# Memory squares inside the up loop, a regrouped third feed-forward entrance, a norm read from its bank, and a shifted mixer weave

## The edit

Five things are done.

1. The memory's squares, before one run of 15 VectorE instructions between the first and second run of turns of the up loop, are made one tile in each of the first six turns, and the last two tiles behind those turns. This holds for both feed-forward layers of the first block.
2. At the third feed-forward's entrance, GpSimd adds up the squares and TensorE takes the column sums once (8 matmuls in place of 64), behind the products of the second panel. ScalarE makes the first panel's high part before the last square of the output product, and the second's after the root.
3. The norm ahead of the first mixer is spread into bank 7, which VectorE reads directly; ScalarE makes no copy of it. VectorE makes all eight scaled tiles and then all eight low parts.
4. In the mixer's weave nearly every attention matmul stands some blocks later; a head's `paired_out` moves into the next head's first panel.
5. In the last head of the second block's memory attention, ScalarE moves the turned probabilities before most of the rounded copies of the branches.

```diff
-            def memory_squares(loads):
-
-                dve.wait_ge(mem_loaded, 16 * loads)
-                mean_step(dve.tensor_tensor(ssum[:, 0:M], memh[:, 0, :], memh[:, 0, :], ALU.mult))
-                for k in range(1, KD):
-                    mean_step(dve.tensor_tensor(sc[:, k % 2, 0:M], memh[:, k, :], memh[:, k, :], ALU.mult))
-                    added = dve.tensor_tensor(ssum[:, 0:M], ssum[:, 0:M], sc[:, k % 2, 0:M], ALU.add)
-                    if k < KD - 1:
-                        mean_step(added)
-                added.then_inc(msums, 1)
+            def memory_square(k):
+
+                dve.wait_ge(msteps, n.at("msteps", 1))
+                dve.tensor_tensor(sc[:, 0, 0:M], tile(memh, k), tile(memh, k), ALU.mult).then_inc(msteps, 1)
+                dve.wait_ge(msteps, n.at("msteps", 2))
+                return dve.tensor_tensor(ssum[:, 0:M], ssum[:, 0:M], sc[:, 0, 0:M], ALU.add)
...
                 for turns, early in EARLY:
-                    if done and loads and turns == EARLY[1][0]:
-                        memory_squares(loads)
-                    with n.turns(dve, turns, FFN_UP) as i:
+                    first = loads and not done
+                    with n.turns(dve, turns, {**FFN_UP, "msteps": 2} if first else FFN_UP) as i:
...
+                            if first and u == 0:
+                                memory_square(i).then_inc(msteps, 1)
+                    if first:
+                        memory_square(turns).then_inc(msteps, 1)
+                        n.past({"msteps": 2})
+                        memory_square(turns + 1).then_inc(msums, 1)
+                        n.past({"msteps": 2})
...
             def branches_turn():
 
-                raw_high(0, lambda k: tile_columns(k))
+                raw_high(0)
                 raw_high(1)
+                n.past({name: ADD_Z[name] for name in ("squares", "sums", "cleared")})
+                norm_columns()
+                raw_low(0)
                 norm_spread()
-                raw_low(0)
                 raw_low(1)
...
             out_product(OUT_Z)
-            for u in range(2):
-                ffn_split(u, n.at("highs"))
+            clear_sum(1)
+            ffn_split(0, n.at("highs"))
+            ffn_split(1, n.at("highs"))
+            pool.wait_ge(cleared, n.at("cleared", 1))
+            for k in range(KD - 1):
+                add_square(k, k % 2)
...
-                for k in range(KD - 2, KD):
-                    square_of(k)
+                square_of(KD - 2)
+                if following:
+                    act.wait_ge(splits, n.at("splits", KD))
+                    act.wait_ge(loaded[0], 16 * n.at("loads0", 1 + KD // RING))
+                    act.wait_ge(products, n.at("products", KD - 1))
+                    act.activation(parts[0][:, 0, :, :], slot[0][:, :, :], ACT.Copy).then_inc(highs, 1)
+                square_of(KD - 1)
...
-            out_product(big8, dves, n.at("dve"), OUT_Z, z_square, freed=-2)
-            for u in range(2):
-                high_part(u, u, 0)
+            out_product(big8, dves, n.at("dve"), OUT_Z, z_square, freed=-2, following=True)
             column_root()
+            high_part(1, 1, 0)
             for k in range(KD):
                 act.wait_ge(xs, n.at("xs", k + 1))
                 raw_tile(k, G_PREF2)
-                tile_square(k, x[:, k, :])
+                square(k, k % 2, x[:, k, :])
...
             memory_pass(2)
-            norm_spread()
+            pe.wait_ge(roots, n.at("roots", 1))
+            emptied(7)
+            for t in range(TT):
+                mm = pe.transpose(bank[7][:, t * P:(t + 1) * P], root_ms[:, t:t + 1].to_broadcast([P, P]), ident)
+            mm.then_inc(spreads, 1)
...
-            next_highs(2, 5)
-            column_root()
+            next_highs(2, 4)
+            root_table()
+            next_highs(4, 5)
+            act.wait_ge(rcp, n.at("rcp", 1))
+            act.activation(root_ms[:, 0:4], ms[:, 0:4], ACT.Sqrt).then_inc(roots, 1)
...
-            norm(G_MIX)
...
+            for k in range(KD):
+                dve.scalar_tensor_tensor(h32[:, k, :], x[:, k, :], params[:, G_MIX + k:G_MIX + k + 1], bank[7][:, :],
+                                         ALU.mult, ALU.mult).then_inc(h32s, 1)
+            dve.wait_ge(h32s, n.at("h32s", KD))
+            dve.sem_inc(free[7], 1)
+            for k in range(KD):
+                dve.wait_ge(hhis, n.at("hhis", k + 1))
+                dve.tensor_tensor(hlo[:, k, :], h32[:, k, :], hhi[:, k, :].bitcast(F32), ALU.subtract).then_inc(hlos, 1)
...
                 else:
-                    dense(q, 0, 3)
+                    dense(q, 0, 5)
+                    paired_out(i - 1)
+                    dense(q, 5, 13)
                     column_sums(NORM_D[i - 1])
-                    dense(q, 3, 6)
+                    dense(q, 13, 15)
                     decayed_scores(i - 1, 0)
-                    dense(q, 6, 9)
+                    dense(q, 15, 17)
                     decayed_scores(i - 1, 1)
-                    dense(q, 9, 12)
+                    dense(q, 17, 20)
                     spread(NORM_D[i - 1])
...
-                    dense(k, 0, 4)
+                    dense(k, 3, 6)
                     column_sums(NORM_Q[i], halves)
-                    dense(k, 4, 10)
+                    dense(k, 6, 11)
                     spread(NORM_Q[i], 2)
...
-                dense(rk, 8, 11)
+                dense(rk, 8, 14)
                 turn_row(i, 0)
-                dense(rk, 11, 19)
+                dense(rk, 14, 20)
                 paired_scores(i, 3)
-                dense(rk, 19, 22)
+                dense(rk, 20, 24)
                 turn_row(i, 1)
-                dense(rk, 22, 24)
-                dense(rg, 0, 8)
+                dense(rg, 0, 10)
                 turn_row(i, 2)
-                dense(rg, 8, 18)
+                dense(rg, 10, 21)
                 turn_row(i, 3)
-                dense(rg, 18, 23)
-                paired_out(i)
-                dense(rg, 23, 24)
+                dense(rg, 21, 24)
+                if i == HEADS - 1:
+                    paired_out(i)
...
-                    for k in range(4):
+                    for k in range(2):
                         branch_high(k)
                 if h >= 1:
                     second_out(h - 1)
                 if h + 1 < HEADS:
                     second_query_tile(h + 1)
+                place_pair(h, 0)
                 if h == HEADS - 1:
-                    for k in range(4, 8):
+                    for k in range(2, 4):
                         branch_high(k)
-                place_pair(h, 0)
...
                 place_pair(h, 1)
-            for k in range(8, 12):
+            for k in range(4, 10):
                 branch_high(k)
+            merge_high(2, HEADS + 1, 2)
             second_out(HEADS - 1)
             n.past(MEM2)
             act.wait_ge(free[7], n.at("free7"))
-            merge_high(2, 1)
-            for k in range(12, 16):
+            for k in range(10, 16):
                 branch_high(k)
```

More of the change, by code:

```diff
@@ L86 @@
 OUT_Z = dict(products=8, splits=8, highs=8, hhis=KD, hlos=KD, free0=4, free1=4, squares=KD, sums=KD - 1)
-ADD_Z = dict(stats=1, free3=1, rcp=1, roots=1, spreads=1, dve=KD, xs=KD, squares=KD, taken=KD - 1)
+ADD_Z = dict(stats=1, free3=1, rcp=1, roots=1, spreads=1, dve=KD, xs=KD, squares=KD, sums=KD - 1, cleared=1)
 ADD_Z_LAST = dict(stats=1, free3=1, rcp=1, roots=1, spreads=1, dve=KD, xs=KD)
@@ L95 @@
 LATE = (0, 1, 2, 4, 5, 6)
-KV1 = dict(products=16, splits=16, highs=16, pieces=2, free0=2, free1=2, free2=2, free3=2, free4=1, free5=1, free6=1, free7=1, sqs=1, rcp=1, rinv=1,
+KV1 = dict(products=16, splits=16, highs=16, pieces=2, free0=2, free1=2, free2=2, free3=2, free4=1, free5=1, free6=1, free7=2, sqs=1, rcp=1, rinv=1,
            turned=1, dve=2)
@@ L369, in build @@
         silus = sem("gates_activated")
+        msteps = sem("memory_square_steps")
         gscaled = sem("gates_scaled_by_the_norm")
@@ L912, in memory_pass @@
                     if q == 0:
-                        emptied(at + t)
+                        emptied(at + t, 1 if at + t == 7 else 0)
                     out = bank[at + t][:, :].rearrange("p (a c) -> p a c", a=4)
@@ L1073, in _ @@
                 else:
-                    dense(q, 0, 3)
+                    dense(q, 0, 5)
+                    paired_out(i - 1)
+                    dense(q, 5, 13)
                     column_sums(NORM_D[i - 1])
-                    dense(q, 3, 6)
+                    dense(q, 13, 15)
                     decayed_scores(i - 1, 0)
-                    dense(q, 6, 9)
+                    dense(q, 15, 17)
                     decayed_scores(i - 1, 1)
-                    dense(q, 9, 12)
+                    dense(q, 17, 20)
                     spread(NORM_D[i - 1])
-                    dense(q, 12, 15)
+                    dense(q, 20, 22)
                     decayed_scores(i - 1, 2)
```

(44 more changed lines are left out.)

## The program it belongs to

```python
def first_block(x, mem, ...):
    x = x + 0.5 * swiglu(rms_norm(x, norm_ffn1), ffn1_w1, ffn1_w3, ffn1_w2)
    x = x + hybrid_mixer(rms_norm(x, norm_mix), w_in, ...)       # retention + differential attention, 4 heads each
    x = x + memory_attention(rms_norm(x, norm_mem_q), rms_norm(mem, norm_mem_kv), ...)
    x = x + 0.5 * swiglu(rms_norm(x, norm_ffn2), ffn2_w1, ffn2_w3, ffn2_w2)
    return rms_norm(x, norm_out)

def second_block(x, mem, ...):
    h = rmsnorm(x, g_pre_mix)
    ...
    y_mem = memory_xattn(q_mem, mem, g_mem, w_mem_kv)             # the last of three branches
    y = (gm[:, :, 0] * (y_nsa @ w_proj_nsa) + gm[:, :, 1] * (y_ml @ w_proj_ml)
         + gm[:, :, 2] * (y_mem @ w_proj_mem))
    x = x + rmsnorm(y @ w_out, g_post_mix)
    h = rmsnorm(x, g_pre_ffn)
    gate, up = split(h @ w_ffn_in)
    return x + rmsnorm((silu(gate) * up) @ w_ffn_down, g_post_ffn)
```

## Where the time went without the edit

| | |
|---|---|
| measured time, median of 3 | 2475.71 us |
| the profiled execution's own time | 2475.27 us |
| its span in the trace | 2473.4 us |
| TensorE (matmul) busy | 2365.0 us, 96% |
| VectorE busy | 875.4 us, 35% |
| ScalarE busy | 872.2 us, 35% |
| GpSimd busy | 1016.5 us, 41% |
| share of TensorE in the chain that ended last | 88% |
| VectorE L2685, both operands in SBUF, 128x512 | 2258 ns mean, 66 times |
| VectorE L2688, one operand in a bank, 128x512 | 688 ns mean, 66 times |

### Profiler output for the unedited kernel

How to read it: one execution, slowest core, us unless ns; L and a number is a source line. 1 busy time by engine, 2 the same in 40 slices (tenths; PEclk the granted TensorE clock), 3 DMA queues, 4 the chain that set the end, 5 groups by cost and what they waited for, 6 DMA issues and landing times.

```text
span 2473.4 us, 28358 instructions
## 1 busy us (share of the span) xinstructions
PE 2365.0 (96%) x10724; PEld 1854.0 (75%) x10724; DVE 875.4 (35%) x1473; ACT 872.2 (35%) x1551; POOL 1016.5 (41%) x502
## 2 busy tenths in 40 slices
PE   7999999999899999999999999999999998999997
PEld 6878887876676688788877655567778877788886
DVE  3343425033323223434131466744531122333411
ACT  4222335144424432223322345634542233222332
POOL 3434457722252354344442522142344443444444
PEclk9999999999899999999998999999999997999999
DMA  4323234322121123232340211021123231332232
GB/s 161 102 85 94 94 95 146 116 69 64 56 69 43 60 93 102 85 95 94 95 151 34 67 37 31 22 60 60 47 83 96 89 95 50 95 101 93 85 95 93
DMA packets 76444, 204.12 MB, mean 83 GB/s; under 512 B 7232, under 2 KB 26176, under 8 KB 75968
## 3 DMA queue, kind: packets, MB, share of 16 engines
q1 hardware_dynamic: 72832, 191.92, 24.8%
q10 hardware_dynamic: 3520, 10.97, 1.2%
HBM read 199.71 MB, written 2.10 MB: 82 GB/s over the span
## 4 chain that ended last, share of the span: by engine, by line
PE 88%; DVE 5%; ACT 4%; issue 1%; POOL 1%; DMA 0%; ACTq 0%; DVEq 0%; POOLq 0%
PE bank L712 15%; PE bank L713 15%; PE bank L719 15%; PE bank L984 5%; PE bank L1205 3%; PE bank L1813 3%; PE bank L1814 3%; PE bank L1818 3%; PE bank L1480 3%; PE bank L1616 2%; PE bank L1542 2%; PE bank L1569 2%; PE bank L1551 1%; PE bank L1496 1%; PE bank L1630 1%
## 5 line engine op out<-in xcount | busy, mean ns | idle before, releaser
L542 POOL TENSOR_TENSOR parts<-slot,parts 128x1024 fp32r<-128x1024 f32 (+3 forms) x322 | 703.0, 2183 | 922.3 <-ACT parts L1894 918.9
L712 PE MATMUL bank<-hhi,parts 128*128 128x512 f32 x1440 | 565.5, 393 | 13.4 <-DVE ex L2683 8.5
L713 PE MATMUL bank<-hhi,parts 128*128 128x512 f32 x1440 | 564.0, 392 | 0.0
L1894 ACT ACTIVATE parts<-slot 128x1024 fp32r<-128x1024 f32 (+2 forms) x284 | 275.0, 969 | 797.3 <-PE bank L719 731.3
L719 PE MATMUL bank<-hlo,parts 128*128 128x512 f32 x1440 | 357.3, 390 | 0.0
L712 PEld LDWEIGHTS bank<-hhi,parts 128*128 128x128 f32 x1440 | 272.6, 189 | 75.9 <-issue 15.2
L713 PEld LDWEIGHTS bank<-hhi,parts 128*128 128x128 f32 x1440 | 272.7, 189 | 56.3
L719 PEld LDWEIGHTS bank<-hlo,parts 128*128 128x128 f32 x1440 | 270.5, 188 | 56.1
L536 POOL TENSOR_TENSOR parts<-slot,lanes 128x1024 fp32r<-128x1024 f32 x44 | 87.1, 1980 | 314.9 <-PE bank L1480 151.8
L2685 DVE TENSOR_TENSOR silu<-silu,rinv 128x512 f32<-128x512 f32 x66 | 149.0, 2258 | 60.4 <-ACT silu L1939 60.4
L2683 DVE TENSOR_TENSOR ex<-bank,rinv 128x512 f32<-128x512 f32 x66 | 45.6, 692 | 287.2 <-PE bank L719 266.5
(11 more groups left out here) (485 smaller groups left out, 3796.6 us busy)
## 6 DMA issues: line engine op xcount, KB each, us to landing
slot<-w SPq DMA_DIRECT2D x264, 512.0 KB, 3.5
slot<-w SPq DMA_DIRECT2D x88, 256.0 KB, 2.7
slot<-w SPq DMA_DIRECT2D x48, 448.0 KB, 3.2
hid<-w SPq DMA_DIRECT2D x8, 512.0 KB, 3.5
x<-xT ACTq DMA_DIRECT2D x4, 512.0 KB, 9.6
hid<-headtab ACTq DMA_DIRECT2D x8, 256.0 KB, 4.0
big<-cmpw ACTq DMA_DIRECT2D x1, 2048.0 KB, 8.9
hid<-w SPq DMA_DIRECT2D x8, 256.0 KB, 2.5
```

What stands on the lines that cost most here:

```text
L542: pool.tensor_tensor(low, w, high.bitcast(F32), ALU.subtract).then_inc(splits, 1)
L712: pe.matmul(out, high[:, k, :], mhi[:, k, :], start=(start and k == 0), stop=False)
L713: pe.matmul(out, low[:, k, :], mhi[:, k, :], start=False, stop=False)
L1894: act.activation(parts[nth % 2][:, 0, 0:kt, :], slot[j][:, 0:kt, :], ACT.Copy).then_inc(highs, 1)
```

## On the chip

The kernel now needs 1.4% less time.

The changed kernel took 2438.98 us (median of 4 runs, 2437.72 to 2440.68) and the kernel before, beside it, 2475.11 us (2471.68 to 2475.83): 36 us less, a ratio of 0.986 with an interval of 0.9845 to 0.9874. The profiled execution took 2438.35 us. The forecast was 2456 us, between 2447 and 2467.

What follows compares the result with a forecast made beforehand. TensorE was taken to bound the kernel, so only its waits, slow stretches and own instructions count. Terms of 10 + 5 + 2 + 2 + 3 = 22 us, less 2, gave 2456 us, between 2447 and 2467.

Steps and rivals of the forecast that it cites:

- The memory squares, 10 us: Behind each of two runs of squares, a 3.4 us TensorE wait and 1.6 us of half clock go: 10 us.
- The mixer, 5 us: In the mixer, later places remove about half of TensorE's waits, 7.1 us for probability rows and 4.7 for squares.
- The norm read from its bank, 2 us: VectorE gets out of GpSimd's way, saving most of TensorE's 2.3 us wait for a split: 2 us.
- The turned probabilities earlier, 2 us: Turning the probabilities earlier saves about 2 of the 3.3 us TensorE waits for them.
- The third entrance, 3 us: Column sums, 12 us, leave TensorE at the third entrance, but tiles must come faster; doubtful, counted as 3 us.
- the alternation: At the third entrance VectorE and GpSimd alternate: two VectorE operations and one add a tile, about 2.6 us, as before.
- 2 us taken off for new small waits: From the 22 us sum of all terms, 2 us are deducted for new small waits.
- The strongest way to the other side: Alternation costs 10 us at the entrance, later mixer places add 16 us of waits: 2482 us; slower had 0.03.

Runs made afterwards that it cites:

- the second: All five parts against the kernel before, measured again on one chip: 2440.95 us beside 2469.46 us, ratio 0.9886 (0.9869 to 0.9902).

## Review

### Why the change was worth more than was forecast

The main cause of the measured outcome is TensorE waiting less, in two places, and running at half clock less behind those waits: 12.7 us in the mixer's dense panels and 10.5 us at the memory squares, 23 of the 31 us that the traces account for.

The first place is the mixer's weave. The dense panels of its four heads took 193.4, 193.4, 190.1, 191.9 and 196.3 us in five traces of kernels with the old weave (mean 193.0), and 180.2, 180.4 and 180.4 us in three with the new one: 12.7 us. One stage row of each sort, the kernel before and the kernel after:

```profile
484.51:677.92 193.41, 179.06 (x841) 131.90 (x840) 63.72 (x204) 92.40 (x175) 54.77 (x24) 0.97 0.21 66
```

```profile
473.42:653.78 180.36, 173.31 (x841) 128.95 (x840) 65.59 (x204) 92.53 (x175) 55.66 (x24) 1.00 0.22 71
```

The same 841 matmuls. Idle, length less busy, is 14.4 us in all five old traces and 7.0 us in all three new ones: 7.3 us of waits. Busy is 175.8 to 181.8 us at a clock of 0.99 to 0.96 in the old, and 173.1 to 173.3 at 1.00 in the new: 5.4 us of clock on average. By the times the weave is worth 8 us alone (4 to 12) and 11 us with the other parts in, less than the stage shows.

Of the 5.4 us of clock, 3.4 us lie ahead of the last head's long wait for a row of probabilities (2.9 to 3.1 us), and they are the surer part: four of the five old traces have half clock in the heads ahead of the last, 3.4 to 10.2 us of it, and no trace with `paired_out` in the next head's panel has any. The other 2.0 us lie behind that wait, and there they are not shown to be the weave's: with only the column sums put back, which left the last head's waits as they were (2.9 and 0.7 us), 1.6 of the 2.0 us came back.

The second is the memory squares behind the sixth turn. Each of the two loops lost a wait of 3.4 us and the half clock behind it: 5.3 us in the second up loop (234.1 to 228.8). In the first the kernel before also had half clock from the start (235.7 us), but three other traces with the squares in their old place have 234.0 to 234.2 us, and four with the new place 228.8 to 228.9: the same again, so 10.5 us; with this part alone the ratio was 0.9949 (0.9935 to 0.9964).

Point by point, as the prediction put it:

- **The memory squares, 10 us: right**, in size and in both halves (3.4 us of wait, 1.6 us of half clock, twice). The squares fit into the turns because VectorE waits there for TensorE; the four instructions left over and the two low parts end before the bank is needed.
- **The mixer, 5 us, "about half" of the 11.8 us of waits: this step failed.** The mechanism was right and the term mis-sized. Of those waits 7.3 us went, and the stage shrank by 12.7 us (8 to 11 us by the times). The waits for rows of probabilities went by half as forecast (7.1 to 3.8), those for the squares nearly whole (4.7 to 0.7). The squares' went nearly whole because `paired_out` (a head's probabilities times its values) moved past the end of a panel, whose copy and high part (1.4 us of ScalarE) had stood between it and the squares. With the column sums put back to 2 matmuls behind `paired_out`, only 0.6 us of wait came back. Besides, the prediction gave the half clock a price behind the memory squares and none here, though it is the same effect on the same engine: 5.4 us. In the kernel before it looked like this behind the third head, the stretches ahead of, in and behind the half clock:

```profile
615.20:622.20 7.00, 5.47 (x26) 3.95 (x27) 0.04 (x1) 3.25 (x6) 1.05 (x1) 1.00 0.22 68
622.20:629.00 6.80, 6.80 (x17) 4.49 (x17) 1.22 (x4) 1.45 (x2) 1.30 (x1) 0.50 0.02 7
629.00:636.00 7.00, 7.00 (x34) 5.39 (x33) 1.78 (x4) 0.97 (x2) 0.00 (x0) 1.00 0.01 2
```

  (Columns: the stretch, its length, busy us and instructions of TensorE, its weight loads, VectorE, ScalarE and GpSimd, the granted clock, DMA share, GB/s.) A wait of 0.7 us ended as the first stretch began, and one of 1.4 us lies in it. TensorE was idle 1.5 us of its 7, and then had half the clock for 6.8 us: 17 matmuls in place of 34.
- **The norm read from its bank, 2 us: right** (2.2 us). The waits of 2.3 and 1.6 us for GpSimd's splits went; a new one of 1.7 us for ScalarE at the transposes of the keys came.
- **The turned probabilities earlier, 2 us: right** (3.3 to 0.8 us, less 0.7 us more wait at the first merge panel).
- **The third entrance, 3 us: right in size; the alternation was real, but the forecast made too much of it.** Four traces with the old entrance have 40.1 to 41.3 us, six with the new one 36.4 to 37.1: 3.9 us. Before and after:

```profile
2067.69:2107.93 40.24, 31.67 (x123) 27.49 (x123) 17.31 (x30) 17.65 (x29) 7.00 (x3) 0.62 0.09 26
```

```profile
2034.24:2071.04 36.80, 21.69 (x76) 14.14 (x75) 26.83 (x30) 16.52 (x28) 18.57 (x11) 0.68 0.08 29
```

  TensorE's busy time there fell by 10.0 us (31.7 to 21.7) and its idle rose by 6.5, since GpSimd's adds and VectorE's operations took turns, 1.76 us against 0.68. The forecast had every tile wait for one add, 2.6 us a tile, as much as before. Before it was 2.56 us, set by TensorE; after it was 2.14 us on average, for only six of the sixteen VectorE operations were held up. With tiles at 2.6 us there would have been no gain from them; seven intervals of 0.4 us less are 2.9 us of the 3.4 between these two rows. With this part alone the ratio was 0.9987 (0.9974 to 1.0001). The Trainium skill says in "SBUF — State Buffer", section "SBUF: two separate sides", that a VectorE instruction with two SBUF inputs and a GpSimd instruction that reads SBUF take their shared port in turn, each for its whole length. The trace agrees: operations with both inputs in SBUF took 1.76 us during the adds, and the one that reads a bank took 0.69 us during a GpSimd split of 2.37 us.
- **2 us taken off for new small waits: this step failed too.** In the mixer 0.2 us came, at the last head's column sums (0.5 to 0.7 us); the new waits elsewhere are inside the terms above.
- **That the base is one number: not seen.** The forecast added its sum to 2475.7 us. The kernel before spread from 2467.0 to 2481.6 us over 45 runs, at granted clocks of 0.976 down to 0.967, with a median of 2471.2 us, while the changed kernel stayed at 2437.7 to 2443.6 us over 8 runs. The first comparison had three of its four runs of the kernel before at 2474.5 to 2475.8 us, so that 36 us stands there, where the second gave 28.5 us. The five terms as the traces size them, 10.5 + 12.7 + 2.2 + 1.8 + 3.9, make 31 us. What the first comparison has beyond that is put down to this spread; it is consistent with the runs and not proved.

The strongest way to the other side, that the engines' taking turns would cost 10 us and the shifted places 16, didn't happen: the taking turns was real, but GpSimd's adds left gaps, and the later places added only those 0.2 us.

What stays open: why a wait brings half clock in one head and not in another. The five traces of the old weave hold fifteen waits of 1.4 us for the squares. Behind five of them the granted clock fell to half within 1.5 us, behind the other ten it didn't, and ahead of the last head it fell nowhere else. With the rows of probabilities alone put back early, their waits of 0.4 and 0.7 us stood in every head, and the clock did not fall ahead of the last head. That points to the 1.4 us waits, and it is not shown: the kernel that was to bring them back, with only the column sums early, brought 0.6 us of wait in all. In the last head the row wait of 2.9 to 3.1 us stands in all ten traces, and half clock follows it within the stage in nine; what decides it there is open too.

### What to carry to other kernels

Price a removed TensorE wait at more than its length where the trace shows the granted clock fall behind such waits: here 7.3 us of waits took 5.4 us of half clock with them, part of it in a place where it comes and goes, and 3.4 us took 1.6 us. Look for it at each wait: here it stood behind some of the waits of 1.4 us and more, and not behind those of 0.4 and 0.7 us alone. Before setting a range, ask whether the base itself is one draw of several: the kernel before spread over 15 us. And moving sums from TensorE to GpSimd frees TensorE's time only as far as VectorE isn't held up in its turn: 10 us of busy time freed gave 3.9 us.

### What the runs showed of the hardware

- Waits far shorter than the 3.4 us behind the memory squares were followed by the fall to half clock (1.2 GHz of 2.4): waits of 0.7 and 1.4 us, the second ending 7.0 us after the first began, then 6.8 us at 0.50.
- Whether the fall comes differs from one execution to the next with the same instructions in the stage: its clock was 0.96, 0.97, 0.98 and 0.99 in five traces of one weave. The Trainium skill says in "TensorE: Matmul & The Clock Gate", section "What's actually happening", that the gate runs freely against the kernel's start, so that the number of slow matmuls varies between runs. The spread of the kernel before, with its clock from 0.967 to 0.976, agrees.
- Time saved in one stage was partly given back in the next: the first block's memory attention took 169.9 to 170.1 us in the six traces whose mixer ended with a last part of 55.8 to 56.3 us, and 167.4 to 167.5 us in the four others, three of which had 59.0 or 59.1 us there. Both cases occur with either weave, and the two stages together took 225.8 to 226.6 us in nine of the ten traces, so the -2.9 and +2.4 us of the table say little about the change.
